# Layer-norm hand-over between two GEMM phases: square sums folded on GpSimd, weight-unit splits and shifts reordered

### What is the reference?

```python
def rms_norm(x, w):
    y = xf * lax.rsqrt(jnp.mean(xf * xf, axis=-1, keepdims=True) + EPS)
...
        h = rms_norm(x, norm_w[layer]) * (1.0 + scale) + shift
        proj = h @ w_in[layer]
...
        x = x + gate * y
...
    for i in range(DEPTH_2):
        ...
        h = layer_norm(ALPHA * h + out.astype(h.dtype), ln_g[i], ln_b[i])
    return h
```

### Which lines change?

At the end of a layer-norm phase TensorE no longer sums acc[1] and the squares of tiles 0, 1, 12, 13 and 14 ahead of the meeting; GpSimd adds the squares of tiles 12, 13, 14 and of 2, 3 onto tiles 0 and 1 (three more additions, one moved to the step behind the last block), and behind the meeting TensorE sums acc[1], tile 15, and three tiles of squares (0, 1, 15). VectorE shifts one pair instead of two before the reciprocal, and then shifts one pair ahead of scaling. ScalarE makes the high part of pair 0 behind the affine step of pair 1. Units n0+2 and n0+3 are split at steps 2 and 5 on both engines (before: 3 and 5 on ScalarE, 5 and 7 on VectorE; the first layer and the second layer count two pairs as one step). In the second layer's norm the reciprocal of 128 x 512 is two of 128 x 256.

```diff
@@ -543,7 +543,7 @@
 
             def scalar(act):
                 if before:
-                    before.begin_scalar(act, lambda i: split_hi(act, n0 + AHEAD + (i >= 3) + (i >= 5)))
+                    before.begin_scalar(act, lambda i: split_hi(act, n0 + min(2 + (i + 1) // 3, RING)))
                 for g in range(slots):
                     split_hi(act, ends[g] + 1 + AHEAD)
                     if scalar_early:
@@ -559,7 +559,7 @@
 
             def vector(dve):
                 if before:
-                    before.begin_vector(dve, lambda i: split_lo(dve, n0 + AHEAD + (i >= 5) + (i >= 7)))
+                    before.begin_vector(dve, lambda i: split_lo(dve, n0 + min(2 + (i + 1) // 3, RING)))
                 for g in range(slots):
                     split_lo(dve, ends[g] + 1 + AHEAD)
                     if vector_side:
@@ -889,9 +889,8 @@
                 for i in range(n):
                     ready(act, i)
                     self.whole_scalar(act, i)
-
-                    if out and i != 1:
-                        self.make_high(act, max(i - 1, 0))
+                    if i and out:
+                        self.make_high(act, i - 1)
                     split(i)
                 if out:
                     self.make_high(act, n - 1)
@@ -915,7 +914,7 @@
                 self.half, self.mean, self.off = (at_work(f"ln_{name}{n}", [P, T], 48 + i)
                                                   for i, name in enumerate(("half", "mean", "off")))
                 self.acc = [at_work(f"ln_acc{n}_{i}", [P, T], 51 + i) for i in range(2)]
-                self.added, self.squares_added = signal("ln_added", 13), signal("ln_squares_added", 3)
+                self.added, self.squares_added = signal("ln_added", 13), signal("ln_squares_added", 6)
                 self.half_summed, self.half_ready = signal("ln_half_summed", 1), signal("ln_half_ready", 1)
                 self.centred, self.squared = signal("ln_centred", KT), signal("tiles_squared", KT)
                 self.means, self.vars, self.spread = signal("ln_means", 1), signal("tiles_summed", 1), signal("ln_spread", 1)
@@ -929,25 +928,17 @@
                 self.out = out
 
             def sum(self, pe, half):
+
                 pe.wait_ge(self.added.sem, self.added.at((7, 13)[half]))
                 one = pe.matmul(self.sums[half], const("over_d"), self.acc[half][:, :], start=True, stop=not half)
-                if not half:
-                    one.then_inc(self.half_summed.sem, 1)
-
-            def sum_squares(self, pe, k):
-
-                if k < 2:
-                    pe.wait_ge(self.squares_added.sem, self.squares_added.at(3))
-                pe.wait_ge(self.squared.sem, self.squared.at(max(k + 1, 12)))
-                return pe.matmul(self.var, const("over_d"), self.d[:, k, :], start=(k == 0), stop=(k == KT - 1))
+                if half:
+                    pe.wait_ge(taken["dve"], self.counts[KT - 1])
+                    one = pe.matmul(self.sums[1], const("over_d"), xT[:, KT - 1, :], start=False, stop=True)
+                one.then_inc((self.means if half else self.half_summed).sem, 1)
 
             def tensor(self, pe, r):
                 if r == 9:
                     self.sum(pe, 0)
-                if r == 15:
-                    self.sum(pe, 1)
-                    for k in (0, 1, 12, 13, 14):
-                        self.sum_squares(pe, k)
 
             def gpsimd(self, pool, r):
 
@@ -961,8 +952,9 @@
                     pool.tensor_tensor(acc, acc if b % 8 > 1 else xT[:, b - 1, :], xT[:, b, :], ALU.add) \
                         .then_inc(self.added.sem, 1)
                 d = self.d
-                steps = {12: [(d[:, 0:4, :], d[:, 4:8, :], 8)],
-                         13: [(d[:, 0:4, :], d[:, 8:12, :], 12), (d[:, 0:2, :], d[:, 2:4, :], 12)]}
+                steps = {12: [(d[:, 0:4, :], d[:, 4:8, :], 8)], 13: [(d[:, 0:4, :], d[:, 8:12, :], 12)],
+                         14: [(d[:, 0, :], d[:, 12, :], 13)], 15: [(d[:, 1, :], d[:, 13, :], 14)],
+                         16: [(d[:, 0:2, :], d[:, 2:4, :], 14), (d[:, 0, :], d[:, 14, :], 15)]}
                 for n, (to, of, squares) in enumerate(steps.get(r, ()), r - 12):
                     pool.wait_ge(self.squared.sem, self.squared.at(squares))
                     if n:
@@ -994,10 +986,12 @@
                     self.centre(dve, *self.at[r])
 
             def begin_tensor(self, pe):
-                pe.wait_ge(taken["dve"], self.counts[KT - 1])
-                pe.matmul(self.sums[1], const("over_d"), xT[:, KT - 1, :], start=False, stop=True) \
-                  .then_inc(self.means.sem, 1)
-                self.sum_squares(pe, KT - 1).then_inc(self.vars.sem, 1)
+                self.sum(pe, 1)
+                pe.wait_ge(self.squares_added.sem, self.squares_added.at(6))
+                pe.wait_ge(self.squared.sem, self.squared.at(KT))
+                for k in (0, 1, KT - 1):
+                    one = pe.matmul(self.var, const("over_d"), self.d[:, k, :], start=(k == 0), stop=(k == KT - 1))
+                one.then_inc(self.vars.sem, 1)
 
             def begin_scalar(self, act, split):
                 self.square(act, KT - 1, KT)
@@ -1033,17 +1027,16 @@
                 dve.wait_ge(ordered.sem, ordered.step())
                 dve.wait_ge(self.vars.sem, self.vars.at(1))
                 dve.tensor_tensor(norm_root[:, :], self.var, self.off[:, :], ALU.subtract).then_inc(self.spread.sem, 1)
-                for p in range(2):
-                    self.shift(dve, p)
+                self.shift(dve, 0)
                 dve.wait_ge(self.rooted.sem, self.rooted.at(1))
                 dve.reciprocal(norm_root[:, :], norm_root[:, :]).then_inc(ordered.sem, 1)
                 dve.wait_ge(ordered.sem, ordered.step())
                 pieces = KT // 2
                 for p in range(pieces + 1):
+                    if p + 1 < pieces:
+                        self.shift(dve, p + 1)
                     if p < pieces:
                         self.scale(dve, p)
-                    if p + 2 < pieces:
-                        self.shift(dve, p + 2)
                     if p >= 2 and self.out:
                         self.make_low(dve, p - 2)
                     split(p)
@@ -1135,8 +1128,9 @@
             def begin_vector(self, dve, split):
                 ordered = order["vector"]
                 dve.wait_ge(self.rooted.sem, self.rooted.at(1))
-                dve.reciprocal(self.root[:, :, :], self.root[:, :, :]).then_inc(ordered.sem, 1)
-                dve.wait_ge(ordered.sem, ordered.step())
+                for v in range(2):
+                    dve.reciprocal(self.root[:, v, :], self.root[:, v, :]).then_inc(ordered.sem, 1)
+                    dve.wait_ge(ordered.sem, ordered.step())
                 for c in range(5):
                     for v, (x, y) in enumerate(((xT, self.tmp), (ctxT, ctxT)) if c < 4 else ()):
                         dve.tensor_tensor(y[:, 4 * c:4 * c + 4, :], x[:, 4 * c:4 * c + 4, :],
```

### Where does the old version spend its time?

How to read it: one execution, slowest core, us unless ns; L and a number is a source line. 1 busy time by engine, 2 the same in 40 slices (tenths; PEclk the granted TensorE clock), 3 DMA queues, 4 the chain that set the end, 5 groups by cost and what they waited for, 6 DMA issues and landing times.

```text
span 3619.6 us, 60203 instructions
## 1 busy us (share of the span) xinstructions
PE 3411.6 (94%) x25613; PEld 3065.3 (85%) x25613; DVE 1956.6 (54%) x2697; ACT 1846.3 (51%) x2906; POOL 434.0 (12%) x592
## 2 busy tenths in 40 slices
PE   6899999999899999999999999999989999899798
PEld 2577777778688999999999989999989899788797
DVE  1423222232455455666666465555576555899756
ACT  1344433322456744767766345555455564676444
POOL 0010101101000000000000010000010002688301
PEclk9999999999999999999999999999999999899899
DMA  9654555532233455555554545455545345333354
GB/s 384 220 174 141 170 178 190 200 124 98 76 123 128 157 175 176 169 192 178 171 188 157 182 158 175 169 169 168 170 147 169 123 136 180 114 127 129 106 180 146
DMA packets 157963, 589.83 MB, mean 163 GB/s; under 512 B 18352, under 2 KB 18384, under 8 KB 156032
## 3 DMA queue, kind: packets, MB, share of 16 engines
q1 hardware_dynamic: 135216, 497.64, 40.7%
q0 software_dynamic: 21904, 86.24, 7.0%
q10 hardware_dynamic: 576, 2.10, 0.2%
HBM read 583.69 MB, written 2.21 MB: 162 GB/s over the span
## 4 chain that ended last, share of the span: by engine, by line
PE 64%; PEld 12%; DVE 10%; DMA 6%; ACT 5%; issue 3%; PEldq 0%; POOL 0%; DVEq 0%; SPq 0%; ACTq 0%; POOLq 0%
PE psum_all L513 18%; PE psum_all L515 17%; PE psum_all L517 17%; PEld psum_all L517 4%; PEld psum_all L513 4%; PEld psum_all L515 4%; DMA raw<-in_stream 4%; DVE w_lo L459 2%; DMA mod_early<-in_stream 2%; PE psum_all L725 2%; ACT w_hi L452 1%; PE psum_all L1333 1%; DVE s_vd L2912 1%; PE psum_all L1303 1%; DVE s_vb L2911 1%
## 5 line engine op out<-in xcount | busy, mean ns | idle before, releaser
L513 PE MATMUL psum_all<-act_hi,w_hi 128*128 128x256 f32 (+1 forms) x6704 | 2055.6, 307 | 73.6 <-DVE act_lo L884 46.4
L515 PE MATMUL psum_all<-act_lo,w_hi 128*128 128x256 f32 (+1 forms) x6704 | 2019.0, 301 | 0.0
L517 PE MATMUL psum_all<-act_hi,w_lo 128*128 128x256 f32 (+1 forms) x6704 | 2017.6, 301 | 0.0
L459 DVE TENSOR_TENSOR w_lo<-raw,w_hi 128x1024 fp32r<-128x1024 f32 x866 | 1077.6, 1253 | 1248.0 <-ACT w_hi L452 1246.2
L513 PEld LDWEIGHTS psum_all<-act_hi,w_hi 128*128 128x128 f32 x6704 | 1293.9, 193 | 170.7 <-issue 101.7
L452 ACT ACTIVATE w_hi<-raw 128x1024 fp32r<-128x1024 f32 x866 | 910.5, 1057 | 854.7 <-DMA raw<-in_stream 852.6
L515 PEld LDWEIGHTS psum_all<-act_lo,w_hi 128*128 128x128 f32 x6704 | 1294.9, 193 | 42.5 <-issue 3.4
L517 PEld LDWEIGHTS psum_all<-act_hi,w_lo 128*128 128x128 f32 x6704 | 1293.5, 193 | 42.0
L699 POOL DMA_DIRECT2D mod_late<-in_stream x128 | 67.6, 532 | 660.5 <-PE psum_all L725 557.5
L961 POOL TENSOR_TENSOR ln_acc<-xT 128x256 f32<-128x256 f32 x8 | 5.9, 737 | 1018.2 <-DVE xT L1698 1018.2
L644 PE MATMUL psum_all<-mod_early,s_silu 128*32 128x512 f32 x256 | 57.6, 639 | 29.4 <-DMA mod_early<-in_stream 29.1
(11 more groups left out here) (475 smaller groups left out, 3316.6 us busy)
## 6 DMA issues: line engine op xcount, KB each, us to landing
raw<-in_stream SPq DMA_DIRECT2D x866, 512.0 KB, 3.3
mod_late<-in_stream POOLq DMA_DIRECT2D x128, 512.0 KB, 5.1
mod_early<-in_stream SPq DMA_DIRECT2D x64, 512.0 KB, 8.9
ssd_seg<-acs_rows POOLq DMA_DIRECT2D x8, 1536.0 KB, 6.7
ctxT<-in_ctx SPq DMA_DIRECT2D x2, 2048.0 KB, 13.9
xT<-in_x SPq DMA_DIRECT2D x1, 2048.0 KB, 15.9
fox_key_cum<-cum_rows POOLq DMA_DIRECT2D x1, 2048.0 KB, 8.7
out<-xT SPq DMA_DIRECT2D x4, 512.0 KB, 2.6
```

Source lines behind the costliest of these rows:

```text
L459: dve.tensor_tensor(w_lo[:, n % RING, :], raw[:, n % RING, :], w_hi[:, n % RING, :].bitcast(F32), ALU.subtract).then_inc(lo_ready, 1)
L513: pe.matmul(sums, w_hi[:, n % RING, cols], block.rhs(kk, True, block.width), start=(kk == 0), stop=False)
L515: pe.matmul(sums, w_hi[:, n % RING, cols], block.rhs(kk, False, block.width), start=False, stop=False)
L517: last = pe.matmul(sums, w_lo[:, n % RING, cols], block.rhs(kk, True, block.width), start=False, stop=(kk == block.kt - 1))
```

### How long did it take before?

| | |
|---|---|
| median of 3 runs | 3621.41 us (3620.9 to 3625.35) |
| the profiled execution | 3621.41 us, span 3619.6 us |
| PE busy | 3411.6 us (94%) |
| DVE busy | 1956.6 us (54%) |
| ACT busy | 1846.3 us (51%) |
| POOL busy | 434.0 us (12%) |
| wait of PE (L513) for DVE act_lo L884 | 46.4 us in 13 waits |
| chain that ended last | PE 64%, PEld 12%, DVE 10%, DMA 6%, ACT 5% |

### What was expected?

TensorE bounds most of the span; where the change acts it waits for a VectorE chain, with ScalarE beside it. Terms 2.2 + 2.2 + 3.0 + 1.2 + 0.3 + 0.5 - 1.6, about 7.5 us slower: 3628.5 us, range 3619 to 3637.

### Faster or slower?

New time over old: 1.0073, so slower.

The changed kernel takes 3647.77 us (median of 4 runs, 3644.67 to 3650.87) against 3621.15 us (3620.71 to 3625.35): a ratio of 1.0073, 95% interval 1.0059 to 1.0085, so 26.6 us slower. The forecast was 7.4 us slower, in a range that ended at 3637 us.

What follows compares the result with a forecast made beforehand.

Steps and rivals of the forecast that it cites:

- The step that failed: Layer-norm meetings: GpSimd ends last with one 256-column addition; earlier by 1.1 us (SSD), 1.2 (FOX), 0.9 (MLA), 2.1 (output).
- The mis-sized term: Behind each layer-norm meeting: six extra TensorE passes, 0.23 us each, some hidden, cost about 0.4 us each time.
- the split: Behind the reciprocal: VectorE stalls about 1.7 us, spends 1.2 us on w_lo; fourth act_lo comes 3.5 us later.
- the reciprocal: In the layer norm: no longer behind the second shift, 0.5 us; that shift (0.6 us) precedes the first scaling instead.
- The second layer: Second layer: loses about 1.2 us.
- the first: First layer: loses 0.3 us.
- The output norm: Layer norm at the output: gains 1.6 us.
- GpSimd's additions: GpSimd's additions of squares slow VectorE by perhaps 0.5 us.
- the 3 us behind MLA: Hand-over behind MLA: the fourth act_lo, which releases TensorE for good, comes 3 us later net.
- The rival in the prediction: TensorE, at low clock and not held by the fourth act_lo, makes up its late start: about 3618 us; no separate chance.

Runs made afterwards that it cites:

- the three parts alone: Kernel before with only the sums changed, only the split steps, or only the orders: 3638.14, 3635.25 and 3627.48 us.

### Why was the prediction wrong?

**The main cause.** The kernel became 26.6 us slower, not 7.4, because the square sums given to GpSimd did not bring the four layer-norm meetings forward and slowed TensorE behind them. The prediction had this part at 5.3 us gained against 1.6 us paid and a slow-down of 0.5, so 3.2 us faster. With the sums changed alone the kernel was 16 us slower (ratio 1.0051, 1.0037 to 1.0065). The gap of 19 us is as large as the whole miss. With the same work moved behind the meeting, but without GpSimd's added work, it was only 6.6 us slower (1.0017, 1.0005 to 1.0029). The early split of weight units is the other large part of the loss, but most of it was foreseen: putting it back in the changed kernel took 14 us off, and alone it cost 13 us.

**The step that failed: the meetings were to come 0.9 to 2.1 us sooner, since GpSimd would end soon behind the last block.** Forecast: 5.3 us gained in four meetings. Measured, from the last take (VectorE's addition of the last block's product onto xT) to VectorE's first work behind the meeting: +0.4, -0.3, -0.4 and +2.7 us, so 2.5 us lost. Three things were left out.

- The last squares are late. ScalarE makes them in a queue in which splits of weight units wait for their transfers: behind SSD tile 13 was centred by 2139.96 and squared only at 2149.34. So GpSimd's three additions start at 2149.82 and end at 2153.55, 2.1 us after the last take began. The prediction counted one addition.
- The additions share the time with VectorE. The first, 256 columns wide, took 1.46 us beside a w_lo and an ln_d of VectorE, and 256 columns take 0.74 us alone; the others (512 and 256 wide) took 1.27 and 0.72 us, with 0.14 us between them. That makes 3.73 us. The 256-column ln_d took 0.94 us there and 0.43 us behind the meeting. The Trainium skill (SBUF — State Buffer, section "SBUF: two separate sides") calls the port pair that the two engines share an exclusive lock, between a VectorE operation with two inputs in SBUF and a GpSimd operation that reads SBUF; w_lo and ln_d have two such inputs, and these durations agree.
- GpSimd's drain counts. Behind SSD it ends 0.8 us behind the end of the last addition. At the output it takes 6.07 us from the start of that addition, in both kernels. The kernel before hid it behind blocks still being multiplied.

The reading under this step was off too. TensorE's squares ended at 2158.53, 2.0 us past the start of VectorE's idle time and not 2.4; 2.38 us is the whole idle time until VectorE's next instruction.

**The mis-sized term: six more passes behind the meeting were to cost 0.4 us each time.** The number of passes was priced rightly, at the wrong clock. From ln_d (VectorE's first work behind the meeting) to norm_root it took 4.1 to 4.7 us instead of 2.1 to 2.2: 8.9 us over four meetings, not 1.6. TensorE had been idle for 3.2 to 5.5 us while the meeting waited for GpSimd. The granted clock behind it was about half (0.51 behind SSD), and from one pass to the next it took 0.43 us instead of 0.22; behind FOX and MLA the last two or three passes ran at the full clock again. With six useless matmuls put ahead of the meeting in the changed kernel, the clock stayed at 1.00 and the step behind SSD took 2.66 us, 0.5 above the old 2.12: the forecast 0.4 was near at full clock. The steps of that kernel were 6.8 us shorter in all, but its total was 3645.83 us beside 3647.77, which is within the noise, so what the clock costs in the total is not shown. With all sixteen passes behind a meeting that did not wait for GpSimd, norm_root started as early as before in three hand-overs (4.80 to 4.84 us behind the last take, before 4.92 to 5.02). So the work that the change took off TensorE's queue ahead of the meeting had cost nothing net there, and it kept the clock up. The Trainium skill (TensorE: Matmul & The Clock Gate, section "What's actually happening") puts it as "the default state is throttled, and activity releases the throttle"; the granted clock of the kernel with the useless matmuls agrees with it.

**Right in its steps: the split.** VectorE was to wait about 1.7 us for w_hi, and the low part of the fourth pair (the fourth act_lo) was to come 3.5 us later behind the reciprocal. Measured: 1.69 us, and 13.34 instead of 9.83 us in three hand-overs, 10.5 us in all. It is made of the split steps (12.62 us when changed alone) and the later first high part with the new order of shifts (11.07 us when changed alone). The totals show more than these steps: with the old split steps the chain is 6.8 us shorter in all and the kernel 14 us.

**Right: the reciprocal.** It no longer stands behind the second shift: 0.53 us sooner in each layer norm, 0.5 forecast.

**Small terms.** The second layer was to lose 1.2 us and lost 0.5 to 0.8; the first was to lose 0.3 and lost 0.3. The output norm was to gain 1.6 us and lost 4.6, by the two failed steps. GpSimd's additions were to slow VectorE by 0.5 us; VectorE's busy time rose by 4.1 us (1956.6 to 1960.7), and what of that reached the path is not shown. The forecast's terms add up to 7.8 us, not 7.5, and the 3 us behind MLA is 0.5 more than its own parts give (3.5 less 0.9 and 0.5, plus 0.4).

**The rival in the prediction** (TensorE makes up its late start, 3618 us) did not come: TensorE waits for each act_lo up to the fourth in the changed kernel too. Behind MLA the fourth is not the last: TensorE waits for later ones as well, 0.80 and 0.53 us in the changed kernel and once 0.62 us before.

**What stays open.** These steps give about 20.7 us. The medians are 26.6 us apart, and the two profiled executions, from which the steps are read, 29.9 us. Of the rest the traces show two pieces behind the fourth act_lo: behind SSD TensorE waits 5.26 instead of 4.31 us for a later w_lo, and behind MLA 0.7 us more for later act_lo. TensorE's clock was at its lower level for 217 us after and 188 us before. All of that difference lies in the stretches from each of the four meetings to 35 us behind it (84 us after, 55 before); elsewhere it is 133 us in both. Part of it is the slow passes counted above, part falls in waits, where it costs nothing, and part behind the hand-overs; one profile of each kernel can't say how much of this the change brings. Nor do the totals of the three parts alone (16, 13 and 5 us) add up to 26.6; with a spread of the kernel before of 3613 to 3631 us they are not that sharp.

### What carries over to other kernels?

Moving work of an engine from ahead of a meeting to behind it gains nothing by itself if the work is needed there anyway, and it loses where another engine then ends last. Ask first who ends last once the work is gone, with that engine's slowest drain and its durations beside the others. Price TensorE's work behind a wait at the clock that the wait leaves it, not at the clock of the rows before. A split of a weight unit that is moved ahead of the activations' low parts costs twice, by its own time (1.2 us here) and by the wait for the other engine's half (1.7 us).

### What did the runs show of the hardware that was not expected?

GpSimd's drain took 6.07 us in the phase that ends in the output norm, 3.3 us at the hand-over into the second layer and 0.9 to 1.9 us behind SSD, FOX and MLA, in both kernels, each counted from the start of the last addition; why it is longer there was not tried. Ten passes of 128x256 f32 behind a meeting held the full clock after a wait of 1.1 us that followed twelve passes, and ran at half of it after an idle time of 4.85 us. An ln_d of 128x1024 on VectorE took 1.22 us alone and 3.43 us beside an addition of 128x1024 on GpSimd that took 2.5 us.
